# Moving the sum-of-squares additions of thirteen norms from VectorE to GpSimd in an eight-core decoder trunk

## The diff under test

The additions of three norms stay on VectorE as they were: the mixer norms of the tile passes 0 and 1 and the MLP norm of tile pass 0. The seven additions of each of the other thirteen norms (mixer t = 2 to 7, MLP t = 1 to 7), 91 in all, leave VectorE's string and are issued by GpSimd, with the same operands, types and semaphores. `ADD_AT` gives each addition its place in GpSimd's stream of weight loads: behind load `_at + 13`, where `_at` is the last weight group whose product ScalarE evicts before the square (for an `FS`, the output product of that block). That load waits for TensorE's reading of group `_at + 1`. GpSimd runs its instructions in order. VectorE's order is otherwise unchanged.

```diff
 DVE_SEQ = """
 AAAAxAAAxxxddddxxxxhhhhhhEdhdchEcEddEcgggvviskspkAAAAAAAkphhhhhyyRhhhpRmnnnoaaavbbbvcOOOcBBOOcBOBOOBBBffffffff
-UVsUUVVUUVViUUVVUUVUVVUVUVAAUUVVUUVVsUUAVAAUAVVUUVAUVVgDggDkkDpkphhhhhhyyDRhhpmRnnnDoDaaabbbvcOOOOODDBcvOBBBOO
...
+UVsUUVVUUVViUUVVUUVUVVUVUVUUVVUUVVsUUVUVVUUVUVVgDggDkkDpkphhhhhhyyDRhhpmRnnnDoDaaabbbvcOOOOODDcvOOOcPfffffffPf
...
@@
 STREAM = [(t, g) for kind, t, s in PE_ORDER for g in weights_of(kind, s)]
 QI = {tg: qi for qi, tg in enumerate(STREAM)}
+
+ADD_AT = {}
+_at = _last = 0
+for _kind, _t, _s in ACT_ORDER:
+    if _kind == "U":
+        _at = QI[_t, G_UP(_s, 1)]
+    elif _kind == "I":
+        _at = max(_at, QI[_t, G_IN(_s)])
+    elif _kind == "FS":
+        _at = max(_at, QI[_t, G_OUT(_s)])
+    if (_kind == "MS" and _t > 1 or _kind == "FS" and _t > 0) and _s > 0:
+        _last = max(_last, min(_at + NW + 1, len(STREAM) - 1))
+        ADD_AT.setdefault(_last, []).append((_kind, _t, _s - 1))
@@ def pool_program():
+        def MA(t, a):
+            if a == 0:
+                e.wait_ge(s_mg, MGI[t - 1, "MN", 0])
+            e.wait_ge(s_mad, 7 * t + a)
+            e.wait_ge(s_msq, 8 * t + a + 2)
+            e.tensor_tensor(out=sumM if a == 6 else sq(t, 0), in0=sq(t, 0), in1=sq(t, SQ_SLOT[a + 1]),
+                            op=ALU.add).then_inc(s_mad, 1)
+
+        def FA(t, a):
+            e.wait_ge(s_fad, 7 * t + a)
+            e.wait_ge(s_fsq, 8 * t + a + 2)
+            e.tensor_tensor(out=sumF if a == 6 else sqF[:, 0, :], in0=sqF[:, 0, :], in1=sqF[:, SQ_SLOT[a + 1], :],
+                            op=ALU.add).then_inc(s_fad, 1)
+
@@
             e.dma_start(out=wbf[sl][:, 0:n], in_=src).then_inc(s_wld[sl], 16)
+            for name, ta, a in ADD_AT.get(qi, ()):
+                if name == "MS":
+                    MA(ta, a)
+                else:
+                    FA(ta, a)
```

More of the change, by code:

```diff
@@ L100 @@
 AAAAxAAAxxxddddxxxxhhhhhhEdhdchEcEddEcgggvviskspkAAAAAAAkphhhhhyyRhhhpRmnnnoaaavbbbvcOOOcBBOOcBOBOOBBBffffffff
-UVsUUVVUUVViUUVVUUVUVVUVUVAAUUVVUUVVsUUAVAAUAVVUUVAUVVgDggDkkDpkphhhhhhyyDRhhpmRnnnDoDaaabbbvcOOOOODDBcvOBBBOO
[L102 to L110, removed]
+UVsUUVVUUVViUUVVUUVUVVUVUVUUVVUUVVsUUVUVVUUVUVVgDggDkkDpkphhhhhhyyDRhhpmRnnnDoDaaabbbvcOOOOODDcvOOOcPfffffffPf
+PPUUPiPPPVUVUVVdUsVUUVVUUsVVUUVVUUVUVVUUVVUUVVUVUVUUVVgDkgDpgkkpDDhhhhyRyDphhhhRmnnnDobbbaavavOOcOOODODOOccfff
+sPPffffPPfUPPsUPPVUVUVUVUVVUUVVUVUUVUVVUUVViUUVVUUVVUVUVUUVVggDkDgphhkkypDyDRhhhphhhRmDaDnnnoaabbbcOvDDOOOcvOO
+OcPOffffffffPPPPUPPPUVVUVUVsUVUUisVVUUVVUUVVUVUUVVUUVVUUVVUVUVUUVVgDggkDkpkDhphDhhyhyRpDRhhhmnnnDoaaabbbDODOOc
+OOOcOvvOPscPfPffffffPfPPPPUUVVsUVUUVUVVUUiVVUVUUVVUUVVUVUUVVUVUVUVUVUUVVgDggkDkkyphDhhhpyhRhhhpDRmDDnnnoavaabb
+bODOODcOOcOOOcvPPPffffffffPPPPeePUUVVUUsVVUUeVeVsUUeiVeVUUVVeUVUUVVUUzzzzzzVVUUVzVUVUUzVVUUVVDgggDkkDphkhhhhhh
+hpyyRDpmRDnnnoDDDaaabbbvcOcOOOcOOOOPPsvPPifffffffPfPPeeUUPVsVUVeUUVVUUVVUUVVeeeUUeVVUUVVUVzUVUVUUVVUUVVzzzUUVV
+ggDzkkDpyygpkDDRmpnDRnnoDaDaabbbODOOOOOOOzzPPffffffzffPPPPPePeUUeVVUUeVVUVUVUUeVVeUVUeVUUVzVUUVVUUVVUUVVzUVUVU
+UVVDDDDDDDDzzzzLLzLLLLLzLLLLLLLLLZZZZZZZZZZZZZZZZ
 """
```

## The program it belongs to

```python
def rmsnorm(x, gain):
    xf = x.astype(jnp.float32)
    y = xf * lax.rsqrt(jnp.mean(xf * xf, axis=-1, keepdims=True) + EPS)
    return (y * gain.astype(jnp.float32)).astype(x.dtype)

def reference(x, p, norm_mix_gain, w_in, ...):
    for i in range(DEPTH):                       # 2
        h = rmsnorm(x, norm_mix_gain[i])
        z = h @ w_in[i]                          # 1024 -> 3072
        ...                                      # three causal mixers on slices of z, giving y
        x = x + y @ w_out[i]                     # 1024 -> 1024
        x = x + conv_ffn(rmsnorm(x, norm_ffn_gain[i]), ffn_w_up[i], ffn_conv_w[i], ffn_w_down[i])
        gate = jax.nn.sigmoid((x @ ple_w_gate[i]).astype(jnp.float32))
        x = x + (gate * (p[i] @ ple_w_proj[i]).astype(jnp.float32)).astype(dt)
    return rmsnorm(x, final_norm_gain)
```

## Where the time went without the edit

| | before |
|---|---|
| time, median of 3 runs (range) | 1625.5 us (1625.44 to 1626.78) |
| the profiled execution's own time | 1635.43 us |
| its span on the slowest core, core 7 | 1634.4 us |
| spans of the cores 0 to 3 / 4 to 7 | 1622.4 to 1625.3 / 1630.6 to 1634.4 us |
| mean granted TensorE clock, cores 0 to 3 / 4 to 7 | 0.995 to 0.996 / 0.988 to 0.991 |
| busy, core 7: TensorE (PE) | 1590.7 us, 97% |
| VectorE (DVE) | 1359.8 us, 83% |
| ScalarE (ACT) | 1113.0 us, 68% |
| GpSimd (POOL), issue of weight loads | 505.9 us, 31% |

### Profiler output for the unedited kernel

One profiled execution on the slowest core, in us unless ns is written; L12 is line 12 of the kernel. 1 busy time (PEld: TensorE's weight loads), 2 busy tenths in 40 slices (PEclk: granted clock), 3 DMA queues, 4 the chain that ended last, 5 costly groups with the idle time before them and its releaser, 6 DMA issues.

```text
span 1634.4 us, 29280 instructions; the slowest of 8 cores (1622.4 to 1634.4 us)
## 1 busy us (share of the span) xinstructions
PE 1590.7 (97%) x8963; PEld 754.1 (46%) x8963; DVE 1359.8 (83%) x2400; ACT 1113.0 (68%) x2093; POOL 505.9 (31%) x950
## 2 busy tenths in 40 slices
PE   5899999999999999999999999999999999999996
PEld 2534444444444454445444444444444444544444
DVE  6988897698977889777996789878898788979956
ACT  4967775788656676578866768557776577757734
POOL 3123233223332333323333233332333323333340
PEclk9999999999999999999999999999999999999998
DMA  9999999999999999999999999999998999999995
GB/s 177 178 162 148 151 123 188 162 161 146 130 148 164 149 136 131 160 158 152 129 139 158 154 153 126 135 156 146 154 178 126 162 161 149 153 146 161 162 163 138
DMA packets 147861, 248.11 MB, mean 152 GB/s; under 512 B 16000, under 2 KB 53504, under 8 KB 147712
## 3 DMA queue, kind: packets, MB, share of 16 engines
q0 software_dynamic: 137248, 229.04, 96.4%
q1 hardware_dynamic: 10464, 17.18, 3.8%
HBM read 466.76 MB, written 8.39 MB: 291 GB/s over the span
## 4 chain that ended last, share of the span: by engine, by line
PE 85%; DVE 8%; ACT 2%; issue 2%; DMA 2%; SPq 0%; POOL 0%; DVEq 0%; ACTq 0%; POOLq 0%
PE ps_accF L477 42%; PE ps_accM L477 26%; PE ps_po L477 18%; DVE sb_fbuf L1018 2%; DMA sb_wbf<-w 1%; ACT sb_fbuf L717 1%; DVE sb_rU L1018 1%; DVE sb_x_res L1018 1%; DVE sb_x_res L1015 1%; DMA sb_x_res<-x 1%; DVE sb_hyM L1015 0%; DVE sb_hyM L1018 0%; DVE sb_rU L1211 0%; DVE sb_Pm L1015 0%; ACT L713 0%
## 5 line engine op out<-in xcount | busy, mean ns | idle before, releaser
L1328 POOL DMA_DIRECT2D sb_wbf<-w x928 | 494.7, 534 | 1081.2 <-PE ps_accF L477 519.4
L1018 DVE SCALAR_TENSOR_TENSOR sb_fbuf<-sb_fbuf,sb_par 128x512 bf16<-128x512 bf16 x704 | 481.7, 747 | 50.4 <-ACT sb_fbuf L717 49.6
L477 PE MATMUL ps_accF<-sb_a_buf,sb_wbf 128*128 128x512 bf16 x1904 | 433.6, 382 | 0.8 <-DVE sb_x_res L1015 0.5
L477 PE MATMUL ps_accF<-sb_hyF,sb_wbf 128*128 128x512 bf16 (+1 forms) x1536 | 335.5, 371 | 1.8 <-ACT sb_hyF L717 0.8
L477 PE MATMUL ps_po<-sb_hyF,sb_wbf 128*128 128x512 bf16 x1408 | 318.9, 380 | 0.4 <-issue 0.3
L477 PEld LDWEIGHTS ps_accF<-sb_a_buf,sb_wbf 128*128 128x128 bf16 x1904 | 183.8, 98 | 220.9 <-issue 16.3
L477 PE MATMUL ps_accM<-sb_hyM,sb_wbf 128*128 128x512 bf16 x1096 | 255.2, 381 | 1.3 <-DVE sb_hyM L1018 1.1
L477 PEld LDWEIGHTS ps_accF<-sb_hyF,sb_wbf 128*128 128x128 bf16 x1536 | 149.7, 98 | 171.2 <-issue 9.8
L477 PEld LDWEIGHTS ps_po<-sb_hyF,sb_wbf 128*128 128x128 bf16 x1408 | 137.7, 98 | 167.5 <-issue 3.5
L717 ACT ACTIVATE sb_fbuf<-sb_fbuf 128x512 bf16<-128x512 bf16 x176 | 109.4, 629 | 88.9 <-DVE sb_fbuf L1018 87.0
L477 PEld LDWEIGHTS ps_accM<-sb_hyM,sb_wbf 128*128 128x128 bf16 x1096 | 106.7, 98 | 128.8 <-issue 10.4
(11 more groups left out here) (204 smaller groups left out, 1792.8 us busy)
## 6 DMA issues: line engine op xcount, KB each, us to landing
sb_wbf<-w POOLq DMA_DIRECT2D x672, 256.0 KB, 6.7
sb_wbf<-w POOLq DMA_DIRECT2D x128, 192.0 KB, 5.4
sb_wbf<-w POOLq DMA_DIRECT2D x128, 160.0 KB, 5.2
sb_x_res<-x SPq DMA_DIRECT2D x3, 2048.0 KB, 19.7
out<-sb_x_res SPq DMA_DIRECT2D x24, 256.0 KB, 8.3
sb_a_buf<-w POOLq DMA_DIRECT2D x7, 512.0 KB, 11.4
sb_x_res<-x SPq DMA_DIRECT2D x8, 256.0 KB, 7.7
out<-sb_x_res SPq DMA_DIRECT2D x16, 128.0 KB, 1.9
```

The costliest lines, as they stand in the source:

```text
L477: return e.matmul(out, lhsT, rhs, start=start, stop=stop, skip_group_check=skip)
L1018: return e.scalar_tensor_tensor(out=out, in0=in0, scalar=scalar, in1=in1, op0=op0, op1=op1)
L1328: e.dma_start(out=wbf[sl][:, 0:n], in_=src).then_inc(s_wld[sl], 16)
```

## Measured

New time over old: 1.0223, so slower.

The changed kernel takes 1662.2 us (median of 4 runs, 1661.6 to 1663.3) against 1626.0 us (now of 4 runs): ratio 1.0223, 95% interval 1.0211 to 1.0235. It is slower by 36 us. The prediction was 1627 us within 1621 to 1642, so the time lies outside the range.

A forecast was written before the change was run, and what follows sets the result against it. TensorE was taken to bound the kernel, with a gain ceiling of about 4 us. Losses at thirteen norms, less up to 3 us given back by VectorE, made about +1.5 us: 1627 us predicted, range 1621 to 1642.

The forecast's parts named there:

- TensorE bounds the kernel, and the gain has a ceiling of about 4 us: Between 100 and 1580 us, where nearly all moved additions run, TensorE idles only about 4 us, capping the gain.
- GpSimd's time for an addition, 0.7 to 1.4 us: Behind GpSimd's weight loads, an addition takes one to two times VectorE's time, 64 to 127 us in all.
- A few additions in a row do not starve the weight ring: In GpSimd's load stream, twelve slots give 21 us from issue to use, landing takes 6.7, five additions 7 us.
- Losses of 0 to 0.5 us for each of thirteen norms, partly given back by a freer VectorE: At norm matmuls and ScalarE's later squares: slower chain and SBUF interference, up to 3 us given back, net about +1.5 us.
- The strongest way to the other side: Each GpSimd addition holds up VectorE 1.4 us, 65 us more; a quarter reaches TensorE: 1642 us; chance of slower 0.38.

## Looking back

### Why the prediction was wrong

**The main cause.** While GpSimd adds two SBUF tensors, VectorE's instructions with two SBUF inputs stand still. The change took 62.6 us of additions from VectorE, and the lengths of its other instructions grew by 54 us, 46 of them in instructions with two inputs in SBUF: four multiply-adds of the MLP's convolution that take 2.74 us took 5.78 while two GpSimd additions lasted 3.07. In the up projections ScalarE's SiLU waits for these multiply-adds and TensorE for ScalarE's evictions, so TensorE, idle 4 us in the middle of the kernel before, was idle 32. The proof is a kernel with a memset (a fill with a constant) in place of each moved addition, with the same waits, at the same place and about as long (1.34 to 1.36 us), but without reads from SBUF: its multiply-adds were back at 746 ns from 786, and it took 1632.5 us instead of 1662.2. So about 30 of the 36 us need the hold-up, the clock that fell behind the waits included. The rule is in the Trainium skill, SBUF — State Buffer, "Who interferes with whom": a VectorE instruction with two SBUF inputs contends with a GpSimd instruction that reads SBUF, not with one that only writes it. This case agrees on both sides, 786 ns beside additions and 746 beside memsets.

**TensorE bounds the kernel, and the gain has a ceiling of about 4 us.** Nothing speaks against it. With memsets of 0.97 us, which freed VectorE of 45 us net, the kernel took 1628.5 us, no less than before, though the norms' steps were still longer in it (0.97 us against 0.69). An engine that is 83% busy and off the bound gave nothing back when it was relieved.

**GpSimd's time for an addition, 0.7 to 1.4 us.** Right, at the upper end: 1.29 to 1.41 us, 1.9 to 2.05 times VectorE's 0.69. That is the ratio which the Trainium skill states in GPSIMD Engine Reference, section 3, for longer rows.

**A few additions in a row do not starve the weight ring.** Right: the changed kernel's TensorE waited for no weight load, and loads landed in 6.5 us against 6.7.

**Losses of 0 to 0.5 us for each of thirteen norms, partly given back by a freer VectorE.** This is the step that failed. It lumped two things into one small term, without a row for the second: the chain (slower additions delay the norm matmul and the later squares) and the hold-up of VectorE by GpSimd. The chain alone fits it: 6 us for thirteen norms with memsets of the additions' length, 0.5 each, and only 3.1 us of the changed kernel's TensorE waits were for GpSimd. The hold-up cost some 30 us more, where the whole term had room for 6.5, and there was no freer VectorE to give anything back (1358.6 us busy after, 1359.8 before).

**The strongest way to the other side.** It said that each addition holds up VectorE for as long as it takes, and that a quarter of the 65 us which this adds to VectorE reaches TensorE: 1642 us. The mechanism was the right one. Its price had two errors. VectorE's load did not rise at all, as the stretching (54 us) was less than half of the 121.8 us for which GpSimd added, not all of it. And it let a quarter of that rise reach TensorE, by which nothing would have, when 28 us of idle TensorE came from a VectorE that was no busier. What counts is which work is held up: with the mixer norms' additions alone on GpSimd the kernel lost 28.7 us, and these fall on the convolution of the up projections (747 to 785 ns), where VectorE sets the pace; with the MLP norms' alone it lost 9.1 us, although VectorE's busy time fell by 11 us net (1359.8 to 1348.7).

**What stays open.** How the cost splits between the hold-up by itself and its coming on top of the longer chain. With additions for which nobody waits, the kernel lost 41 us when VectorE kept all its own work (busy 51.6 us longer), and 7 us when it was relieved and the hold-up was 17.5 us; neither has the size of the changed kernel. Whether additions spaced further apart would cost less was not tried: with at most one behind a weight load a norm's additions took as long from first to last as in the changed kernel, and the time was 1667.0 us. About 8 of the 36 us come with TensorE's granted clock (0.988 to 0.994 for the changed kernel, 0.993 to 0.996 before). At one place 16 matmuls behind 4.0 us of idle time took 5.00 us instead of 3.62, and the changed kernel's slowest core shows four such places in mid-kernel, behind waits of 2.4 to 4.0 us. But behind another wait, of 2.55 us, the clock stayed at full speed, and what decides between them is open.

### What to carry to other kernels

Work that moves from VectorE to GpSimd is not off VectorE: here VectorE's two-input instructions waited while GpSimd read SBUF, so price the move by the instructions that will run beside it, in the stage where it lands, and not by the two engines' busy shares. Where the bounding engine is 99% busy, as TensorE was in the middle of this kernel, there is next to nothing to win and the hold-up is all loss. A test that swaps the moved instruction for one of the same length that reads nothing separates the hold-up from the delay, and must match the length: here 0.97, 1.34 and 1.83 us gave losses of 2, 6 and some 30 us.

### What the runs showed of the hardware that was not expected

- Beside memsets on GpSimd, which only write SBUF, VectorE's one-input multiplications with 16-bit tensors got longer, 350 to 403 ns with memsets of 1.34 us, while its two-input multiply-adds did not.
- A memset on GpSimd went by elements, not bytes: 1024 elements of two bytes took 0.97 us, 2048 single bytes 1.83 us.
- The chain of squares and additions has a sharp knee: memsets of 1.34 us in place of the additions cost 6 us in all, those of 1.83 us (the last step 2.4) about 30, with 13.1 us of waits of norm matmuls for GpSimd where it was 2.5. Both prices hold one-input multiplications that got longer, by 15 and 20 us in all.
- Short additions hold VectorE up less than their length: pairs of 124 elements lasted 103 us in all and stretched VectorE's work by 17.5 us, pairs of 240 lasted 153 and stretched it by 51.6, while the 91 additions of 512 lasted 121.8 and stretched it by 54. The short ones were in bfloat16, and VectorE kept its own additions beside them (in part shortened), so length is not the only difference.
